# Late adaLN blocks moved into the merged projections and the scan, x loaded ahead of the first blocks, and the rotated q and k summed on GpSimd

**Profile.** One profiled execution on the slowest core, in us unless ns is written; L12 is line 12 of the kernel. 1 busy time (PEld: TensorE's weight loads), 2 busy tenths in 40 slices (PEclk: granted clock), 3 DMA queues, 4 the chain that ended last, 5 costly groups with the idle time before them and its releaser, 6 DMA issues.

```text
span 1860.3 us, 29933 instructions; the slowest of 8 cores (1835.8 to 1860.3 us)
## 1 busy us (share of the span) xinstructions
PE 1431.0 (77%) x10338; PEld 945.2 (51%) x10338; DVE 1237.7 (67%) x1902; ACT 904.4 (49%) x1518; POOL 377.6 (20%) x410
## 2 busy tenths in 40 slices
PE   0666844776998988689895784467699898867987
PEld 0334532435886544348653453243588754533863
DVE  1676477837998346749865747874799934674874
ACT  1533663436555446345643367433655554633562
POOL 1442005710000200510034200571000020061000
PEclk9978976988999989799997897688899999978999
DMA  9967311363423331289736630105442334127965
GB/s 184 171 105 125 70 23 43 58 101 70 92 55 68 64 69 20 50 138 175 126 68 102 122 72 7 43 1 90 81 92 36 61 71 75 34 50 112 163 116 164
DMA packets 49956, 156.52 MB, mean 84 GB/s; under 512 B 13840, under 2 KB 21904, under 8 KB 40592
## 3 DMA queue, kind: packets, MB, share of 16 engines
q0 software_dynamic: 27072, 130.65, 41.0%
q1 hardware_dynamic: 22736, 23.96, 4.1%
HBM read 271.83 MB, written 13.39 MB: 153 GB/s over the span
## 4 chain that ended last, share of the span: by engine, by line
PE 35%; DVE 25%; issue 17%; DMA 8%; ACT 7%; POOL 5%; SPq 1%; DVEq 1%; POOLq 0%; ACTq 0%
PE psd L629 10%; DVE uacc L1835 10%; DMA wbuf<-wpk 6%; DVE actT L1825 5%; PE psd L998 4%; PE psd L893 4%; PE psd L666 2%; PE psd L833 2%; POOL X L1897 2%; PE psd L702 2%; PE psd L1023 2%; PE psd L769 2%; DMA xT<-xT 2%; DVE cacc L1587 2%; PE psd L778 1%
## 5 line engine op out<-in xcount | busy, mean ns | idle before, releaser
L1023 PE MATMUL psd<-h2T,wbuf 128*128 128x258 bf16 x4224 | 480.2, 275 | 33.6 <-DVE h2T L1556 28.9
L1023 PEld LDWEIGHTS psd<-h2T,wbuf 128*128 128x128 bf16 x4224 | 409.4, 98 | 105.0 <-issue 43.3
L504 POOL DMA_DIRECT2D wbuf<-wpk x168 | 90.0, 538 | 1156.7 <-PE psd L1023 495.5
L629 PE MATMUL psd<-actT,wbuf 128*128 128x512 bf16 x1056 | 243.1, 389 | 24.0 <-DVE uacc L1837 20.7
L1396 ACT ACTIVATE uacc<-psd,pk 128x512 f32<-128x512 f32 x264 | 195.8, 770 | 45.3 <-PE psd L1023 44.5
L1837 DVE SCALAR_TENSOR_TENSOR uacc<-psd,pk,uacc 128x512 f32<-128x512 f32 x264 | 198.2, 751 | 28.5 <-DVE uacc L1835 1.4
L1835 DVE SCALAR_TENSOR_TENSOR uacc<-psd,pk,uacc 128x512 f32<-128x512 f32 x264 | 196.6, 745 | 26.4 <-ACT uacc L1396 26.4
L1778 DVE SCALAR_TENSOR_TENSOR xT<-psd,modT,xT 128x512 f32<-128x512 f32 x96 | 71.8, 748 | 198.5 <-PE psd L629 115.4
L629 PEld LDWEIGHTS psd<-actT,wbuf 128*128 128x128 bf16 x1056 | 105.1, 100 | 152.8 <-issue 38.5
L1384 ACT ACTIVATE uacc<-uacc 128x512 f32<-128x512 f32 x132 | 83.4, 632 | 191.7 <-DVE uacc L1837 191.6
L893 PE MATMUL psd<-X,cmat 128*128 128x384 f32 x192 | 95.2, 656 | 39.9 <-POOL X L1897 39.9
(11 more groups left out here) (218 smaller groups left out, 2111.4 us busy)
## 6 DMA issues: line engine op xcount, KB each, us to landing
wbuf<-wpk POOLq DMA_DIRECT2D x72, 1024.0 KB, 14.7
wbuf<-wpk POOLq DMA_DIRECT2D x32, 704.0 KB, 8.0
wbuf<-wpk POOLq DMA_DIRECT2D x24, 768.0 KB, 8.2
wbuf<-wpk POOLq DMA_DIRECT2D x32, 256.0 KB, 6.1
xT<-xT SPq DMA_DIRECT2D x24, 256.0 KB, 22.2
yT<-yo SPq DMA_DIRECT2D x24, 256.0 KB, 2.1
o_ssd<-Sst SPq DMA_DIRECT2D x24, 192.0 KB, 2.0
wbuf<-wpk POOLq DMA_DIRECT2D x8, 512.0 KB, 7.7
```

Of the source, the lines that this page charges most:

```text
L629: ins = e.matmul(out=ps[bank][:, :], lhsT=wv[:, kc, :], rhs=bufs[g].actT[:, kc, tb * 512:(tb + 1) * 512], start=(kc == 0), stop=(kc == 21))
L1023: ins = e.matmul(out=pair(pd[u % 4])[:, s2, 0:258], lhsT=wv[:, kc, j * 128:(j + 1) * 128], rhs=B.h2T[:, kc, 2 * p + s2, :], start=(kc == 0 ...
```

**Old kernel.**

| what | before |
|---|---|
| time, median of 3 | 1857.47 us (1857.47 to 1875.55) |
| profiled execution, its own time | 1861.87 us |
| its span, slowest core | 1860.3 us |
| spans of the eight cores | 1835.8 to 1860.3 us |
| granted clock of the dies | 0.887 and 0.886 |
| TensorE busy | 1431.0 us, 77% |
| VectorE busy | 1237.7 us, 67% |
| ScalarE busy | 904.4 us, 49% |
| GpSimd busy | 377.6 us, 20% |
| weights by GpSimd's queue | 130.65 MB |

**Task.**

```python
mod = silu(c) @ w_ada[l] + b_ada[l]                    # 1024 -> 6 * 1024
sh1, sc1, g1, sh2, sc2, g2 = split(mod, 6)
h = rmsnorm(x, norm1_g) * (1 + sc1) + sh1
q, k, v, g, z, xbc, dt_raw, xl, gl = split(h @ w_in)
q, k = rope_2d(q), rope_2d(k)                          # latent tokens only
y_ret = groupnorm(bidir_retention(q, k, v)) * ret_norm_g * silu(g)
xbc = silu(dwconv4(xbc)); y_ssd = rmsnorm((bidir_ssd(xbc, dt) + D * xs) * silu(z))
xl = dwconv4(xl); y_lru = bidir_rglru(xl) * gelu(gl)
x = x + g1 * (concat(y_ret, y_ssd, y_lru) @ w_out)
h = rmsnorm(x, norm2_g) * (1 + sc2) + sh2
x = x + g2 * ((silu(gate) * val) @ ffn_w_down)         # val, gate: width-3 conv of h @ ffn_w_up
```

**Change tried.** The late pieces of `w_ada` leave the retention of the first group. In both layers 4, 5 and 6 are used after units 7, 10 and 12 of the xbc projection, 7 at the start of the scan stage, and 8 to 11 one after each of the first four chunks of the scan; in layer 0 pieces 0 to 3 of layer 1 follow in chunks 4 to 7, where they had been in chunks 1 to 4. The loads are reordered alike. At the start GpSimd issues the first piece after a table that lies behind the first half of x, and pieces 1 to 3 after the second half of x. The sum of the two products of the rotation moves from VectorE to GpSimd. The zeroing of `KTp`, `Vp` and `Sbf` of the first group is done in one place, as F32 words.

The changed lines, each run with the line before it:

```diff
...
-        ADA = dict(q=(4,), k=(5,), v=(6, 7), s=(8, 9, 10, 11))
+        ADA_MID = {7: 4, 10: 5, 12: 6}
+        ADA_SCAN = {l: ([(l, p) for p in range(8, 12)] + ([(1, p) for p in range(4)] if l == 0 else [])) for l in range(L)}
...
         for l in range(L):
-            ret0 = [p for n in ("q", "k", "v", "g") for p in mine(l, 0, (n,)) + ada(l, ADA.get(n, ()))] + ada(l, ADA["s"])
-            rest = mine(l, 0, ("xbc", 0), ("xbc", 1)) + (ada(1, range(4)) if l == 0 else []) + mine(l, 0, *outs, *ups, ("dn", 0), ("dn", 1))
-            order += ret0 + mine(l, 0, ("lru",), ("z",)) + rest
-            used += ret0 + mine(l, 0, ("z",), ("lru",)) + rest
+            ret0 = mine(l, 0, ("q",), ("k",), ("v",), ("g",))
+            rest = ada(l, range(7, 12)) + (ada(1, range(4)) if l == 0 else []) + mine(l, 0, *outs, *ups, ("dn", 0), ("dn", 1))
+            order += ret0 + mine(l, 0, ("lru",), ("z",), ("xbc", 0), ("xbc", 1)) + ada(l, range(4, 7)) + rest
+            used += ret0 + mine(l, 0, ("z",), ("lru",), ("xbc", 0)) + ada(l, range(4, 7)) + mine(l, 0, ("xbc", 1)) + rest
...
                 src = R.qtmp[i % 4][:] if i < nch else R.Ktok[:, i - nch, :]
-                q.wait_ge(*(at("dve_rope", *K, i) if g == 0 else at("act_rp", *K, i)))
+                q.wait_ge(*(at("pool_rope", *K, i) if g == 0 else at("act_rp", *K, i)))
...
                 M.note("pe_rp", "piece", wi)
-                if (l, g, nm) == (0, 0, "q"):
-                    q.wait_ge(*at("dve_ada", 0, 0))
-                for piece in ADA[nm] if g == 0 and nm != "v" else ():
-                    pe_ada(q, e, l, piece, 7)
...
                 ins.then_inc(*tick("pe_rkv", *K, n))
-            for piece in ADA["v"] if g == 0 else ():
-                pe_ada(q, e, l, piece, 7)
...
                     scores(w + 1)
-                if g == 0 and w % 3 == 2:
-                    pe_ada(q, e, l, ADA["s"][w // 3], 7)
...
             q.wait_ge(*at("act_rln", *K, 3 * ntb - 1))
-            q.wait_ge(*(at("dve_ada", l, 4) if g == 0 else at("dve_ryt", *K, 3 * ntb - 1)))
+            if K == (0, 0):
+                q.wait_ge(*at("dve_ada", 0, 0))
+            elif g == 1:
+                q.wait_ge(*at("dve_ryt", *K, 3 * ntb - 1))
...
                     turn(2)
+                if g == 0 and x in ADA_MID:
+                    q.wait_ge(*at("act_sm", *K))
+                    pe_ada(q, e, l, ADA_MID[x], 6)
...
             own, kvp, cb, so = scan_banks(g)
-            if g == 1:
+            if g == 0:
+                pe_ada(q, e, l, 7, 6)
+            else:
...
                     q.wait_ge(*at("dve_st", *K, c - 1, 0))
-                elif g == 1:
-                    q.wait_ge(*at("dve_res2", l, 0, 11))
+                else:
+                    q.wait_ge(*(at("dve_ada", l, 4) if g == 0 else at("dve_res2", l, 0, 11)))
...
                     turn(c - 1)
-                if K == (0, 0) and 1 <= c < 5:
-                    pe_ada(q, e, 1, c - 1, 1)
+                if g == 0 and c < len(ADA_SCAN[l]):
+                    pe_ada(q, e, *ADA_SCAN[l][c], 1)
...
                 q.wait_ge(*at("dve_ylru", l, g))
-                if (l, g) == (0, 0):
-                    q.wait_ge(*at("dve_ada", 1, 0))
+                if g == 0:
+                    q.wait_ge(*at("dve_ada", l, 8))
...
                     if i >= 2:
-                        q.wait_ge(*at("dve_rope", *K, i - 2))
+                        q.wait_ge(*at("pool_rope", *K, i - 2))
...
                     ins.then_inc(*tick("dve_rt", *K, i))
-                    q.wait_ge(*at("dve_rt", *K, i))
-                    if 4 <= i < nch:
-                        q.wait_ge(*at("pe_rT", *K, i - 4))
-                    e.tensor_tensor(out=R.qtmp[i % 4][:] if i < nch else R.Ktok[:, c, :], in0=r1[:], in1=r2[:], op=ALU.add).then_inc(*tick("dve_rope", *K, i))
...
             normed(3 * ntb - 1)
-            if g == 0:
-                dve_mod(q, e, l, 4, 12, 7)
...
+            if g == 0:
+                dve_mod(q, e, l, 4, 8, 6)
...
                     dve_mod(q, e, 1, 0, 4, 1)
+                if g == 0:
+                    dve_mod(q, e, l, 8, 12, 1)
...
             K = (l, g)
-            e.memset(ap=R.Vp[:], constant=0.0)
-            e.drain().then_inc(*tick("pool_zero", *K))
+            if g == 0:
+                for i in range(2 * nch):
+                    if i == nch:
+                        load_free(q, e, rank[l, g, ("q",)])
+                    q.wait_ge(*at("dve_rt", *K, i))
+                    if 4 <= i < nch:
+                        q.wait_ge(*at("pe_rT", *K, i - 4))
+                    e.tensor_tensor(out=R.qtmp[i % 4][:] if i < nch else R.Ktok[:, i - nch, :], in0=R.rt1[i % 2][:], in1=R.rt2[i % 2][:], op=ALU.add).then_inc(*tick("pool_rope", *K, i))
+            else:
+                e.memset(ap=R.Vp[:], constant=0.0)
+                e.drain().then_inc(*tick("pool_zero", *K))
...
                 ins.then_inc(*tick("pool_V", *K, c))
-                if K == (0, 0) and 3 <= c < 6:
-                    load_free(q, e, rank[1, 0, ("ada", c - 3)])
+                if g == 0 and 2 <= c < len(ADA_SCAN[l]) + 1:
+                    al, piece = ADA_SCAN[l][c - 2]
+                    load_free(q, e, rank[al, 0, ("ada", piece)])
...
             e.dma_start(out=onesb[:], in_=cmat_d[4]).then_inc(*tick("ld_pool", "onesb", by=16))
-            e.memset(ap=bufs[0].ret.KTp[:], constant=0.0)
-            q.wait_ge(*at("ld_pk", 1))
-            load_next(q, e, 4)
+            q.wait_ge(*at("ld_tab", 0))
+            load_next(q, e, 1)
             q.wait_ge(*at("ld_x01", 7))
+            load_next(q, e, 3)
+            q.wait_ge(*at("w3", 0))
...
                     q.wait_ge(*at("act_h", l, g, 1, 1, 7))
-                if (l, g) != (0, 0):
+                if g == 1:
                     e.memset(ap=B.ret.KTp[:], constant=0.0)
-                else:
+                if (l, g) == (0, 0):
...
                 if g == 0:
-                    e.memset(ap=B.ret.Sbf[:], constant=0.0)
+                    for z in (B.ret.KTp, B.ret.Vp, B.ret.Sbf):
+                        e.memset(ap=z[:].bitcast(F32), constant=0.0)
+                    e.drain().then_inc(*tick("pool_zero", l, g))
                 pool_ret(q, e, l, g, B.ret, nseg)
-                load_free(q, e, rank[l, g, ("xbc", 0)])
+                load_free(q, e, rank[(l, 0, ("ada", 7)) if g == 0 else (l, 1, ("xbc", 0))])
...

```

**After the run.** The edit cost 1.7% of the run time.

The changed kernel is slower. Its median of four runs is 1893.47 us (1885.78 to 1903.77), against 1864.95 us for the kernel before in the same rounds (1857.47 to 1875.55). The ratio is 1.0174, with a 95% interval of 1.0133 to 1.0214. The times of both kernels lie in two groups, 1857.47 twice, 1872.44 and 1875.55 before, and 1885.78, 1886.67, 1900.28 and 1903.77 after, and the two medians alone are 1.5% apart; so the size of the loss is known to some microseconds only. Now and then an execution of any of these kernels takes 1 to 9% longer with a lower granted clock on one die or both; such executions are left out of all medians and ratios.

A forecast was written before the change was run, and what follows sets the result against it. The prediction took weight loads to hold the kernel before in the first group's retention. Gains of 22 (layer 0), 16 (layer 1) and 3 us (start) less 8 for late pieces made 33 us: 1824 us, between 1805 and 1843.

The forecast's parts named there:

- the weight waits leave the retention: First group's retention, both layers: the change takes away all TensorE waits for weights, such as 4.45, 2.42 and 3.71 us in layer 0.
- 22 us in layer 0 and 20 in layer 1: Retention gains: layer 0 10.6 waits, about 8 pieces, some 3 clock; layer 1 8.41 and 3.5 waits, 8 pieces.
- each piece of 0.99 us: Retention: eight modulation weight pieces at 0.99 us of work, about 8 us gained in each layer.
- The 3 us for a better clock in the gate projection: Layer 0 retention: gate projection, 13.50 us for 48 matmuls, gains some 3 us without a gap before it.
- the start gives 3 us: Kernel start: loading x first finishes the norm sooner, but the last modulation piece lands about when it did; 3 us gained.
- the zeroing ahead of the sums costs 4 us in layer 1: Layer 1 retention: zeroing now ahead of the GpSimd additions that the first transposes wait for costs 4 us, leaving 16 gained.
- the sums don't limit: Retention rotation: a GpSimd addition of 384 columns takes half of 1627 ns, less than a projection step.
- late pieces cost 4 us a layer: Projections and scan: eight pieces a layer now stand there; projection loads have idle DMA; 4 us a layer charged, 8 in all.
- The way to the other side: Scan chain stalls 3 us for each of twelve, first pieces 8 us late: 3 us loss, 1860 us; within 1% 0.13, slower 0.03.

**Why the prediction was wrong.**

The prediction was 1824 us with a range from 1805 to 1843. The median was 1893.47 us, 1.0174 times the kernel before. Of its steps:

- **That the weight waits leave the retention: right.** No wait for weights is left there, and the stage from the first state product to the merged projection shrank from 65.4 to 58.3 us in layer 0 and from 65.9 to 57.7 in layer 1 (these and the stages below are of core 5).
- **That 22 us in layer 0 and 20 in layer 1 are gained there: too large.** With both losses below taken out, the way from the first projection of q to the merged projection fell from 114.3 to 105.0 us in layer 0 and from 115.9 to 99.7 in layer 1, so 9 and 16 us. The forecast counted each wait and each piece of 0.99 us in full. But the attention steps did not get shorter by the four pieces taken out of them: from their start to the merged projection it was 37.6 us and became 36.6 in layer 0, and 34.5 and 37.0 in layer 1. In the changed kernel TensorE waits there for VectorE's masked scores, 8.0 us in layer 0 and 9.2 in layer 1. The 3 us for a better clock in the gate projection were 1.4: it took 12.12 us at a granted clock of 0.87 instead of 13.50 at 0.78, on core 1.
- **That the start gives 3 us: right.** The first projection of q begins at 66.7 us where it was 70.0.
- **That the zeroing ahead of the sums costs 4 us in layer 1, and that the sums don't limit: the first size was too small, and one effect was missed.** A sum takes 1.00 us, a little over the forecast half of 1.63, and less than a projection step of 1.47. But VectorE waited 10.22 us for the first one in layer 0, where the forecast had nothing, and 7.65 in layer 1. And with GpSimd busy without a gap to its value products, VectorE's scaling of six numbers took 6.47 us in each layer, for which the forecast had no term. The stage from the first projection of q to the first state product tells the cost: with the late loads and the sums and zeroing on GpSimd it took 59.4 and 53.1 us, and with these back in their old places 46.4 and 41.1. So this term was 25 us and not 4, and the whole kernel took 1835.99 us instead of 1858.47.
- **That late pieces cost 4 us a layer because their loads have idle DMA: this is the step that failed**, together with the term before it. It looked at the DMA's idle time in the projections and at the pieces' work in the scan, and not at which other transfers start when the loads do. With the new order four loads of 1 MB stand right ahead of the initial SSD state, which the state steps need at once. Its landing went from 2.4 us to as much as 17.8, VectorE waited 25.6 us for it over both layers, and the stretch from the scan's first state product to its first decay product grew from 19.9 to 33.1 and 31.8 us. So this term was 25 us and not 8.
- **The way to the other side**, a kernel no faster than before, was forecast from slower steps in the scan's chunks and from late first pieces. The chunks didn't change: 72.4 and 70.5 us before, 72.2 and 70.9 after. The first pieces were not late either, as the start shows. The loss was ahead of the chunks and in the retention, so this rival had the direction by another mechanism.

On core 5 the measured terms add up: 9, 16 and 3 us gained against 25 and 25 lost make 22 us of loss, and its span grew by 23.4.

The measured outcome thus has two causes of about the same size. The first, by the ratios a little the larger, is the time at which the loads of pieces 8 to 10 are issued: with them issued behind the scan's state steps and nothing else altered, the changed kernel was level with the kernel before (1858.47 us, ratio 0.9996, 0.9984 to 1.0008, instead of 1.0174). To hold them only until the initial state had landed was not enough (1881.08 us, ratio 1.0094), since the stores of the states then waited behind them, 8.14 us in one step. The second is the zeroing and the sums on GpSimd at the head of the retention: with them back in their old places and nothing else altered, the kernel was level with the one before too (1866.33 us, ratio 1.0011). Without both, the kernel took 1835.99 us, 1.3% less than before. So what is left of the change, the late pieces out of the retention and x loaded first, does pay: 24 us, where the forecast had 37 for this part (22, 20 and 3, less 8).

How far the two costs overlap stays open to some us. By the ratios the late loads were worth 33 us with the rotation on GpSimd and 26 us with it on VectorE, while the two stretches of core 5 show 25 us; the interval of the changed kernel's ratio alone is 8 us wide to either side. What the part of the zeroing is, apart from the long scaling instruction, was read from the trace (the waits of 10.22 and 7.65 us) and not tried alone.

**What to carry to other kernels.**

Before moving a large prefetch, list the small transfers that a serial chain waits for in the same stretch, stores of a buffer ring included, and issue the prefetch behind the last of them; idle DMA on average says nothing about that moment. Work given to another engine starts behind what that engine already has to do: here the first sum stood behind 6.7 us of zeroing and 4.95 us of idle time. So look at its first use, not at the rate. A short instruction can become the longest one of its stage when the engine beside it runs without gaps.

**What the runs showed of the hardware.**

- With two queues at work, the small transfers went packet for packet with the large ones, 432 against 405 in 24 us, and so got 0.40 of 3.33 MB. Transfers of 192 KB that land in 2.4 us alone took 14.3 to 17.8 us behind the pieces.
- VectorE's scaling of 128 x 6 numbers, 0.17 us by itself, took 6.47 us beside eight GpSimd products without a gap and at most 0.56 us once GpSimd paused for it between pairs. The Trainium skill, "SBUF — State Buffer", section "Who interferes with whom", says that the two engines share a pair of ports as an exclusive lock that is held for a whole instruction. The trace agrees that VectorE was shut out, but for the length of eight instructions, 6.33 us, and not of one of about 0.8 us; where the two differ the measurement decides.
- The product that starts the state steps took 4.18 us instead of 0.95 beside four GpSimd products; that this has the same cause is likely and was not tried. Such products don't always shut VectorE out: in the kernel before, the scaling took 0.23 to 0.34 us beside them, and with the pieces loaded behind the state steps the product took 0.95 us beside eight of them, which then took 7.83 us instead of 6.33. The rows show one difference. In the long cases VectorE's instruction starts 0.12 to 0.19 us ahead of the first GpSimd product (108.85 and 108.97 us, 296.39 and 296.54, 282.13 and 282.32), in the short ones in the midst of them (108.89 with the products from 108.27 on, 281.12 with the products from 276.43 on). No run varied this, so it stays an observation.
- After the last of the three zeroings GpSimd stood idle for 3.60 us in layer 1 and 4.95 us in layer 0 before its first sum, with a drain of its pipeline between the two. The zeroing of 128 x 3072 words of F32 took 2.66 us where 128 x 6144 of bf16 had taken 5.22.
